# Attention probabilities split into fp16 halves as rows and turned by DMA, with the value product two steps behind the scores

### Which function is being tuned?

```python
def attend(qn, qr, kn_, kr_, v_):
    s = (jnp.einsum('bqhd,bkhd->bhqk', qn, kn_) + jnp.einsum('bqhd,bkd->bhqk', qr, kr_)) * scale
    return jnp.einsum('bhqk,bkhd->bqhd', softmax_f32(s, v_.dtype), v_)

def block(i):                       # 128 queries at a time
    sl = lambda a: lax.dynamic_slice_in_dim(a, i * QBLK, QBLK, 1)
    return attend(sl(qn_l), sl(qr_l), kn, kr, v)
o = lax.map(block, jnp.arange(S // QBLK))
```

### Which lines change?

ScalarE and VectorE split the probabilities while they are still rows, in two parts (key columns 0 to 1023, and 1024 to 2303), into `split`, where a part has its high and its low half side by side. SyncE turns each part with one DMA transpose into one of two `pT` buffers (even and odd steps). TensorE's transposes and the copies out of PSUM are gone. The value product is that of two steps before the scores, and is written as three matmuls of 128 columns for each key tile in place of one of 256 and one of 128. The exponentials are three instructions of 1024, 1024 and 256 columns in place of five. The loads of weights go from SyncE's queue to GpSimd's.

```diff
+PARTS = ((0, 2), (2, NS))
+EXPS = ((0, 2), (2, 4), (4, NS))
+NE = len(EXPS)
...
-        pT = [sb(f"pT{s}", [P, KT, P], F16) for s in ("hi", "lo")]
-        o_lo = sb("o_lo", [P, VD])
+        split = [sb(f"split{i}", [P, 2, k1 - k0], F16) for i, (k0, k1) in enumerate(cols)]
+        pT = [[sb(f"pT{i}_{b}", [P, 2 * n, P], F16) for b in range(2)] for i, n in enumerate(tiles)]
...
         def _(sp):
+            def turn(h, i, par):
+                st = h * NT + 2 * i + par
+                for part in range(2):
+                    wait_alone(sp, o_full, st + 1, sp_passed)
+                    wait_alone(sp, lo_ready[part], st + 2, sp_passed)
+                    sp.dma_start_transpose(pT[part][par][:, :, :], split[part][:, :, :].rearrange("p a n -> p (a n)")).then_inc(
+                        pT_in[part][par], 16)
...
+                with sp.Fori(1, HALF_NT) as i:
+                    for par in range(2):
+                        turn(h, i, par)
+                        store(h, 2 * i + par - 2)
...
+        @block.gpsimd
+        def _(pool):
+            def load(h):
...
+                    pool.dma_start(dst, src.rearrange("a (k p) n -> p (a k) n", p=P)).then_inc(w_in, 16)
...
         def _(act):
-            def exps(step):
-                act.wait_ge(max_ready, step + 1)
-                for c, (k0, w) in enumerate(SB):
-                    act.activation(prob[:, k0:k0 + w], s_ps[:, c, 0:w], ACT.Exp, bias=neg_max[:, 1:2], scale=SOFTMAX_SCALE,
-                                   accum_out=rsum[:, c:c + 1]).then_inc(s_free, 1)
+            def exp(n):
+                (a, b), row = EXPS[n], s_ps[:, :, :].rearrange("p c n -> p (c n)")
+                k0, k1 = SB[a][0], SB[b - 1][0] + SB[b - 1][1]
+                act.activation(prob[:, k0:k1], row[:, k0:k1], ACT.Exp, bias=neg_max[:, 1:2], scale=SOFTMAX_SCALE,
+                               accum_out=rsum[:, n:n + 1]).then_inc(s_free, 1)
+            def high_half(part, turned):
+                if turned is not None:
+                    act.wait_ge(*turned)
+                act.activation(split[part][:, 0, :], prob[:, cols[part][0]:cols[part][1]], ACT.Copy).then_inc(hi_ready[part], 1)
+            def step(h, i, par, first=False):
+                st = h * NT + 2 * i + par
+                before = None if first else 16 * (h * HALF_NT + i + par)
+                act.wait_ge(max_ready, st + 1)
+                act.wait_ge(lo_ready[0], st + 1)
+                exp(0)
+                act.wait_ge(lo_ready[1], st + 1)
+                exp(1)
+                act.wait_ge(s_free, (st + 1) * NE + 1)
+                high_half(0, None if first else (pT_in[0][1 - par], before))
+                exp(2)
+                act.wait_ge(s_free, (st + 2) * NE)
+                high_half(1, None if first else (pT_in[1][1 - par], before))
...
         def _(dve):
+            def low_half(st, part):
+                dve.wait_ge(hi_ready[part], st + 1)
+                dve.tensor_tensor(split[part][:, 1, :], prob[:, cols[part][0]:cols[part][1]], split[part][:, 0, :],
+                                  ALU.subtract).then_inc(lo_ready[part], 1)
...
+                chunk_max(st, 0)
+                if old:
+                    low_half(st - 1, 0)
+                for c in range(1, NS):
+                    if c == NS - 1 and old:
+                        inverse(st - 1, 1 - par)
                     chunk_max(st, c)
...
+                row_max()
+                if old:
+                    low_half(st - 1, 1)
+                if out:
+                    output(st - 2, par)
...
         def _(pe):
-            def transpose_probs(n, c):
-                k0, w = SB[c]
-                wait_bank(n + c, 0 if c == 0 else 1)
-                for i in range(w // P):
-                    ins = pe.transpose(tb[c % 2][:, i * P:(i + 1) * P], prob[:, k0 + i * P:k0 + (i + 1) * P], ident[:, :])
-                ins.then_inc(b_full, 1)
...
-                        pe.matmul(o_ps[:, 0:2 * VD], pT[0][:, i, :], v[:, i, :, :].rearrange("p s d -> p (s d)"),
-                                  start=(i == 0), stop=False)
-                        ins = pe.matmul(o_ps[:, 0:VD], pT[1][:, i, :], v[:, i, 0, :], start=False, stop=(i == KT - 1))
+            def output(h, i, par):
+                turned = 16 * (h * HALF_NT + i)
+                pe.wait_ge(o_ready, h * NT + 2 * i + par - 1)
+                pe.wait_ge(b_free, FILLS * h + (0 if isinstance(i, int) else FILLS))
+                for part, (c0, _) in enumerate(PARTS):
+                    pe.wait_ge(pT_in[part][par], turned)
+                    n = tiles[part]
+                    for j in range(n):
+                        key = c0 * KPB + j
+                        ins = three_pass(pe, o_ps[:, 0:VD], [pT[part][par][:, a * n + j, :] for a in range(2)],
+                                         [v[:, key, a, :] for a in range(2)], key == 0, key == KT - 1)
                 ins.then_inc(o_full, 1)
...
+                    for par in range(2):
+                        scores(h, i, par)
+                        output(h, i, par)
```

More of the change, by code:

```diff
@@ L755, in attend @@
         prob = sb("prob", [P, KEYS])
-        pT = [sb(f"pT{s}", [P, KT, P], F16) for s in ("hi", "lo")]
-        o_lo = sb("o_lo", [P, VD])
+        cols = [(SB[a][0], SB[b - 1][0] + SB[b - 1][1]) for a, b in PARTS]
+        tiles = [(k1 - k0) // P for k0, k1 in cols]
+        split = [sb(f"split{i}", [P, 2, k1 - k0], F16) for i, (k0, k1) in enumerate(cols)]
+        pT = [[sb(f"pT{i}_{b}", [P, 2 * n, P], F16) for b in range(2)] for i, n in enumerate(tiles)]
         o_out = sb("o_out", [P, VD])
@@ L760, in attend @@
         neg_max = sb("neg_max", [P, 2])
-        rsum = sb("rsum", [P, NS])
-        inv = sb("inv", [P, 2])
+        rsum = sb("rsum", [P, NE])
+        inv = sb("inv", [P, 4])
         s_ps = ctx.enter_context(nc.psum_tensor("attend_s_ps", [P, NS, BANK], F32))
@@ L777, in attend @@
         max_ready = sem("max_ready")
+        hi_ready = [sem(f"hi_ready{i}") for i in range(2)]
+        lo_ready = [sem(f"lo_ready{i}") for i in range(2)]
+        pT_in = [[sem(f"pT_in{i}_{b}") for b in range(2)] for i in range(2)]
         inv_ready = sem("inv_ready")
         o_full = sem("o_full")
-        o_lo_ready = sem("o_lo_ready")
         o_ready = sem("o_ready")
@@ L783, in attend @@
         sp_passed = sem("sp_passed2")
+        pool_passed = sem("pool_passed2")
         QKF = QB + NS
[L789 to L799, removed]
+        FILLS = QKF + NS
+        LAST = HEADS - 1
+        END = HEADS * NT
+        HALF_NT = NT // 2
         def w_o_chunk(part, h):
             return w_o[part][:, ds(h, 1), :].rearrange("p a n -> p (a n)") if not isinstance(h, int) else w_o[part][:, h, :]
-        END_FILL = PER * HEADS - NS
-        LAST = HEADS - 1
         block = ctx.enter_context(nc.Block())
@@ L811, in _, with store, head @@
             sp.sem_inc(o_stored, 1)
+            def turn(h, i, par):
[5 more added lines that the diff above has]
+                        pT_in[part][par], 16)
+            def store(h, t):
+                rows = ds(t * P, P) if not isinstance(t, int) else slice(t * P, t * P + P)
+                cols = ds(h * VD, VD) if not isinstance(h, int) else slice(h * VD, h * VD + VD)
+                wait_alone(sp, o_ready, h * NT + t + 2, sp_passed)
+                sp.dma_start(io["attn"][rows, cols], o_out[:, :]).then_inc(o_stored, 16)
+            def head(h, first=False):
+                for par in range(2):
+                    turn(h, 0, par)
+                    if not first:
+                        store(h - 1, NT - 2 + par)
+                with sp.Fori(1, HALF_NT) as i:
+                    for par in range(2):
+                        turn(h, i, par)
+                        store(h, 2 * i + par - 2)
+            head(0, first=True)
+            with sp.Fori(1, HEADS) as h:
+                head(h)
+            for par in range(2):
+                store(HEADS - 1, NT - 2 + par)
+            sp.wait_ge(o_stored, 16 * END + 1)
+        @block.gpsimd
+        def _(pool):
             def load(h):
@@ L816, in load @@
                     src = src[ds(h, 1)] if not isinstance(h, int) else src[h:h + 1]
-                    sp.dma_start(dst, src.rearrange("a (k p) n -> p (a k) n", p=P)).then_inc(w_in, 16)
+                    pool.dma_start(dst, src.rearrange("a (k p) n -> p (a k) n", p=P)).then_inc(w_in, 16)
                 rows = ds(h * P, P) if not isinstance(h, int) else slice(h * P, h * P + P)
-                sp.dma_start(w_o_raw[:, :], io["w_o"][rows, :]).then_inc(w_in, 16)
+                pool.dma_start(w_o_raw[:, :], io["w_o"][rows, :]).then_inc(w_in, 16)
             load(0)
-            sp.wait_ge(w_ready, 2)
+            pool.wait_ge(w_ready, 2)
             load(1)
[L825 to L831, removed]
+            with pool.Fori(0, HEADS - 2) as h:
+                wait_alone(pool, w_ready, 2 * h + 4, pool_passed)
                 load(h + 2)
```

(171 more changed lines are left out.)

22 lines of the change are left out of this document (6 added, 16 removed).

### Where does the old version spend its time?

One profiled execution on the slowest core, in us unless ns is written; L12 is line 12 of the kernel. 1 busy time (PEld: TensorE's weight loads), 2 busy tenths in 40 slices (PEclk: granted clock), 3 DMA queues, 4 the chain that ended last, 5 costly groups with the idle time before them and its releaser, 6 DMA issues. The chain is left out here.

```text
span 3165.2 us, 59022 instructions
## 1 busy us (share of the span) xinstructions
PE 2820.8 (89%) x19498; PEld 1853.7 (59%) x19499; DVE 1968.5 (62%) x3332; ACT 1644.1 (52%) x3211; POOL 259.6 (8%) x279
## 2 busy tenths in 40 slices
PE   7899699999999999999999979983999899999860
PEld 2455377676767767676776745552565555555540
DVE  3666466665656666565666644446755678567739
ACT  4566366565656656565665632223544556545534
POOL 0000000000000000000000000203211224122310
PEclk9899899999999999999999989986999999999985
DMA  6322000000000000000000043545976889778839
GB/s 224 120 80 80 27 19 7 19 7 17 7 5 19 7 18 7 17 7 5 7 6 5 7 154 129 115 123 190 336 250 223 294 299 363 261 265 300 327 116 369
DMA packets 175132, 382.10 MB, mean 121 GB/s; under 512 B 19800, under 2 KB 45784, under 8 KB 175072
## 3 DMA queue, kind: packets, MB, share of 16 engines
q1 hardware_dynamic: 158640, 331.13, 29.7%
q0 software_dynamic: 16448, 50.43, 4.4%
HBM read 323.26 MB, written 58.77 MB: 121 GB/s over the span
## 5 line engine op out<-in xcount | busy, mean ns | idle before, releaser
L946 DVE TENSOR_REDUCE attend_mx<-attend_s_ps 128x1 f32<-128x512 f32 (+1 forms) x640 | 403.9, 631 | 282.3 <-PE attend_s_ps L1068 282.3
L847 ACT ACTIVATE attend_pThi<-attend_tp 128x512 f16<-128x512 f32 (+1 forms) x640 | 354.8, 554 | 371.9 <-PE attend_tp L1074 371.2
L867 ACT ACTIVATE attend_prob<-attend_s_ps,attend_neg_max 128x512 f32<-128x512 f32 (+1 forms) x640 | 402.9, 645 | 124.1 <-DVE attend_neg_max L953 124.1
L920 DVE TENSOR_TENSOR attend_pTlo<-attend_tp,attend_pThi 128x512 f16<-128x512 f32 (+1 forms) x640 | 406.5, 635 | 77.8 <-ACT attend_pThi L847 77.6
L1083 PE MATMUL attend_o_ps<-attend_v,attend_pThi 128*128 128x256 f16 x2304 | 393.9, 273 | 0.0
L1085 PE MATMUL attend_o_ps<-attend_v,attend_pTlo 128*128 128x128 f16 x2304 | 387.1, 219 | 0.0
L1074 PE MATMUL attend_tp<-ident,attend_prob 128*128 128x128 f32 x2304 | 357.7, 273 | 15.9 <-DVE attend_pTlo L920 14.1
L1074 PEld LDWEIGHTS attend_tp<-ident,attend_prob 128*128 128x128 f32 x2304 | 285.4, 141 | 123.2 <-DVE attend_pTlo L920 23.4
L1083 PEld LDWEIGHTS attend_o_ps<-attend_v,attend_pThi 128*128 128x128 f16 x2304 | 225.4, 98 | 24.7
L1062 PE MATMUL attend_s_ps<-attend_kThi,attend_qThi 128*128 128x512 f16 (+1 forms) x640 | 229.0, 358 | 9.3 <-DVE attend_kTlo L922 9.3
L1064 PE MATMUL attend_s_ps<-attend_kThi,attend_qTlo 128*128 128x512 f16 (+1 forms) x640 | 228.9, 358 | 0.0
(11 more groups left out here) (283 smaller groups left out, 5596.7 us busy)
## 6 DMA issues: line engine op xcount, KB each, us to landing
shared<-in_w_up SPq DMA_DIRECT2D x64, 1024.0 KB, 7.4
down_raw<-in_w_down SPq DMA_DIRECT2D x64, 1024.0 KB, 7.8
shared<-in_w_gate SPq DMA_DIRECT2D x32, 1024.0 KB, 8.1
gate_raw<-in_w_gate SPq DMA_DIRECT2D x32, 1024.0 KB, 9.1
shared<-in_mod_w SPq DMA_DIRECT2D x8, 2048.0 KB, 7.9
project_x_t<-in_xc SPq DMA_DIRECT2D x9, 1024.0 KB, 8.4
attn<-attend_o_out SPq DMA_DIRECT2D x128, 64.0 KB, 1.6
route_at<-attn SPq DMA_DIRECT2D x16, 512.0 KB, 3.9
```

Of the source, the lines that this page charges most:

```text
L847: act.activation(dst, src, ACT.Copy, scale=scale).then_inc(b_copied, 1)
L867: act.activation(prob[:, k0:k0 + w], s_ps[:, c, 0:w], ACT.Exp, bias=neg_max[:, 1:2], scale=SOFTMAX_SCALE, accum_out=rsum[:, c:c + 1]).then ...
L920: ins = dve.tensor_tensor(lo, src, hi, ALU.subtract)
L946: step.did(dve.tensor_reduce(mx[:, c:c + 1], s_ps[:, c, 0:SB[c][1]], AX.X, ALU.max))
```

### What were the times without the change?

| | before |
|---|---|
| median time (lowest, highest) | 3164.32 us (3159.46, 3171.89) |
| span of the profiled execution | 3165.2 us, 59022 instructions |
| busy over the span: PE, PEld | 2820.8 us (89%), 1853.7 us (59%) |
| busy over the span: DVE, ACT | 1968.5 us (62%), 1644.1 us (52%) |
| 1000 to 1026 us, in the attention: PE, DVE, ACT busy | 26.00, 17.52, 16.29 us |
| same stretch: granted clock, DMA share | 1.00, 0.03 |

### What was expected?

The prediction took the loop through single-buffered split tiles, about 8.1 us against TensorE's 7.8, as the likely bound. With slower transposes it took 8.5 us a step: 1.3 x 128 = 166 us saved, 2998 us, range 2890 to 3250.

### Did it help?

Run time went up by 8.6%.

The changed kernel took 3435.41 us (median; 3432.1 to 3447.72) against 3164.51 us: 1.0856 times the time before, 95% interval 1.083 to 1.0883. It is 271 us slower.

What follows compares the result with a forecast made beforehand.

Steps and rivals of the forecast that it cites:

- TensorE's share: In each attention step: 9.8 us less 1.98 us of transposes leaves 7.8 us; if it sets the step, 2911 us.
- VectorE's work: In each attention step: maxima 3.2 us, low half 2.6 us, small work about 1 us; 6.8 us, below TensorE's 7.8.
- The loop through the split tile: Single-buffered split tiles: high half 1.2 us, low half 1.4, transpose landing 4.9, handovers 0.6; about 8.1 us a step.
- The surcharge for a slower transpose: On the split-tile loop: a microsecond more for the transpose makes the step about 8.5 to 9 us; 8.5 taken.
- the gain of a step: Attention step from 9.8 to 8.5 us: 1.3 us, times 128 steps, 166 us saved.
- The strongest way to the other side: DMA transposes at half the plain rate, 9.8 us for 640 KB: loop 13 us, about 3575 us; slower by over 0.5%: 0.29.

### Why the prediction missed

The forecast was 2998 us, faster than before; measured were 3435.41 us, 8.6% slower than the 3164.51 us before.

**The main cause of the outcome.** The store of an output tile stands in SyncE's queue behind the step's two DMA transposes, the second of which waits for work that VectorE does late in the step. There is a single output tile, and VectorE, whose instructions are in order, waits until its store has landed: 674 us in all. A step of the attention took 11.5 us in place of 9.8, at the full granted clock. With the store issued ahead of the transposes the kernel took 3033.69 us, with a second output tile alone 3040.06 us, against 3435.41 with neither. So the rest of the change is worth a gain of 4%, which this loop turned into a loss.

**TensorE's share: right.** The prediction took 1.98 us of transposes off a step of 9.8 us and had 7.8 us left. With the store issued ahead of the transposes, steps take 7.88 us, TensorE busy throughout. The value product as three matmuls of 128 columns takes a little longer than as two: 12 key tiles take 2.01 us (starts at 1002.32 and 1004.33 us) against 1.98 before (1002.62 and 1004.60 us), about 0.05 us a step, which is most of the difference.

**VectorE's work: right in size, wrong in consequence.** The prediction gave it 6.8 us of work a step, and in the steps it is 6.3 us. The step that failed is the conclusion drawn from that, that VectorE at less than TensorE's 7.8 us cannot set the pace. One of its instructions, the output, waits 5.2 us for the store of the output before, and what follows waits with it. The prediction added up the work of VectorE and put this wait at nothing.

**The loop through the split tile: right in size, but not the tightest.** The single split tile gives a loop too: high half, low half, transpose, and the next high half only when that has landed. The prediction put it at about 8.1 us, with 4.9 us for the landing of 640 KB. The transpose of part two lands 4.98 us after its issue, and with the store issued first the high halves of part two start 7.89 us apart (864.07, 871.96). The surcharge for a slower transpose, which took the forecast to 8.5 us a step, was not there (and 8.1 us with a full microsecond more would be 9.1, not "8.5 to 9"). Advanced Engine Details and Errata of the Trainium skill, section X-Bar Transpose (TRN2), says that transpose DMAs are as fast as regular ones. In the time to landing the trace agrees, with 640 KB in 4.98 us beside a plain load of 512 KB in 3.9 us; in what they take of the DMA engines it does not (0.52 of a full share for each 100 GB/s, against 0.28 without transposes, under the last heading), and there the measurement decides. The prediction followed the transposes to the buffer that they read. It did not look at what else stands in their queue: the store, shown in the diff right behind `turn`. The loop through that queue takes 11.5 us: 6.3 us of VectorE's work, 3.1 us for the issue of the second transpose, 0.5 us to the store's issue, 1.6 us to its landing. That is 1.7 us more than the old step, and in 120 steps 204 us of the 271 lost. Most of the rest lies at the seven changes of heads, 47 us each against 38 before.

**The changes of heads: left out.** The prediction multiplied the gain of a step by 128. With the store issued first, 1.92 us a step are gained, 246 us by that sum, and 132 us were measured. At a change of heads TensorE computes queries and keys, and values two steps later; with 120 plain steps taken off, a change takes 53 us there against 38 before, and with a second split tile as well 42 us. So the single split tile costs about 12 us at each of seven changes by the traces, and 70 us in the time (3033.69 against 2963.99). ScalarE waits for the tile before it copies for TensorE, TensorE idles, and the granted clock over the attention was 0.97 with one split tile, 0.99 with two and 1.00 before. In the first six heads the transposes also run into the load of the next weights: the step next to it took 12.7 to 17.8 us, and 7.6 and 7.9 us in the two heads without a load.

**The strongest way to the other side: the wrong one.** The prediction's case for a slower kernel was slow transposes, at half the plain rate, with 9.8 us for 640 KB. They landed in 4.98 us. With half the bytes turned and the store issued first, the kernel gained 74 us and its steps nothing. What the transposes do add to the 11.5 us is their 3.1 us in the queue, which count only while a store that VectorE waits for stands behind them. The chance of 0.29 for slower stood on a mechanism that did not act; the kernel was slower for another reason.

What stays open: a change of heads takes 42 us even with two split tiles, 4 us more than before, though the step in it is 1.9 us shorter. The load of weights next to the transposes explains a part by the traces, with 16.6 to 20.7 us for the two steps next to it against 15.5 and 15.8 us without it; a run with the load elsewhere was not made.

### What carries over to other kernels?

When a DMA that has to wait for late work is put into a queue, look at every other entry of that queue. A small store behind it is issued only when that work is done and the DMA has been issued. If the store's tile has a single buffer, the engine that fills it stops, and with it all its later instructions. Follow each new wait round to where it closes, through queues as well as buffers, and compare these loops with the busy time of the engines: VectorE was stopped here though it was busy for only 56% of the span. A store that is ready early goes ahead in the queue, or gets a second buffer; either was enough here, for 400 us.

### What did the runs show of the hardware?

A DMA transpose holds the queue of its engine much longer than a plain DMA. In the kernel after, the store of 64 KB is issued in 0.34 us and a plain load of 512 KB in 0.35 us in the median; the transposes of 512 and 640 KB took 1.3 to 6.3 us of issue, 2.98 us for the one of 640 KB shown above, and the store behind them was issued only after that. The tile `pT` over the whole run, and the issue of the plain load:

```profile
L811 SPq DMA_TRANSPOSE attend_pT<-attend_split x256: 1322/2917/6278, 399.3 to 2113.5; - x128
```

```profile
L1237 SPq DMA_DIRECT2D route_at<-attn x14: 338/348/498, 2146.8 to 2339.0; - x14
```

From 860 to 920 us, with the store issued first, the median issue was 2.46 us; with only the high halves turned as well it was 1.24 us, about half:

```profile
L811 SPq DMA_TRANSPOSE attend_pT<-attend_split x10: 1322/2456/3085, 859.1 to 917.1; - x10
```

```profile
L811 SPq DMA_TRANSPOSE attend_pT<-attend_split x9: 1233/1242/1667, 873.5 to 919.2; - x9
```

The landing time is counted from the start of the issue, so a good part of the 4.98 us is the issue itself.

The transposes also keep the DMA engines busy for longer than plain transfers of the same size. From 860 to 884 us, with the store issued first and nearly only transposes under way, the DMA share was 0.81 at 156 GB/s, 0.52 for each 100 GB/s. In the kernel before, from 2000 to 3165 us and without a transpose, it was 0.72 at 257 GB/s, 0.28 for each 100 GB/s:

```profile
2000.00:3165.00 1165.00, 943.87 (x5733) 579.97 (x5730) 751.31 (x732) 546.88 (x551) 259.37 (x274) 0.91 0.72 257
```
